# Three groups of loads of the first layer put behind later events, and the post-mixer norms in an order list of their own, in an eight-core decoder trunk

### What does this kernel compute?

```
for l in range(DEPTH):
    hn = rms_norm(x, pre_mix_norm[l])
    z = hn @ w_in[l]                                     # 1024 -> 1792
    q, k, v, xb, gate = jnp.split(z, splits, axis=-1)
    q = rope(q.reshape(B, L, N_Q_HEADS, HEAD_DIM), pos)
    k = rope(k.reshape(B, L, N_KV_HEADS, HEAD_DIM), pos)
    ...                                                  # window-128 attention with sinks -> o_att, nk, nv
    h_seq, hT, nconv = rg_lru(xb, conv0s[l], h0s[l], ...)
    o_lru = h_seq * jax.nn.gelu(gate, approximate=True)
    merged = jnp.concatenate([rms_norm(o_att, attn_out_norm[l]),
                              rms_norm(o_lru, lru_out_norm[l])], axis=-1)
    x = x + rms_norm(merged @ w_out[l], post_mix_norm[l])
    hf = rms_norm(x, pre_ffn_norm[l])
    f = (jax.nn.silu(hf @ w_gate[l]) * (hf @ w_up[l])) @ w_down[l]   # 1024 -> 2816 -> 1024
    x = x + rms_norm(f, post_ffn_norm[l])
```

### What does the change do?

The step lists, the gates of some loads, the granularity of one wait, and the scheduler's settings change; the arithmetic does not.

- A list T takes the post-mixer norm and the pre-FFN norm out of M.
- The evictions `xb` and `gate` of the next input projection wait for the residual update of their own chunk of `F1`, not for that of chunk 7.
- In the first layer: tile 1's x is loaded when the `xb` evictions of tile 0 are done; the first seven FFN weight buffers are loaded when the q projection's third head pair is done; the copies of the old cache (all layers) move from the start of the recurrent branch to the stores behind it; the transposes, not the first matmul, wait for the identity.
- `LEAD_US` gets an addition by tile (0, 1, later), and `HOLD_NS` of VectorE goes from 100 to 0 ns.

```diff
-        self.lists = {"M": [], "L": [], "F": [], "WM": [], "WF": []}
+        self.lists = {"M": [], "T": [], "L": [], "F": [], "WM": [], "WF": []}
...
         self.add("M", "nmm", bank=sums, item=(8,), **behind)
-        self.add("M", "nrs", bank=sums, **behind)
+        self.add("T", "nrs", bank=sums, **behind)
         for si in range(big):
-            self.norm_sums("M", "post1", t, l, si, 8, "s", "m")
+            self.norm_sums("T", "post1", t, l, si, 8, "s", "m")
...
             for si in reversed(range(len(subs_of(t)))):
-                self.norm_apply("M", "post1", t, l, si, 8)
-            self.pre("M", "pre2", t, l, "s", "m")
+                self.norm_apply("T", "post1", t, l, si, 8)
+            self.pre("T", "pre2", t, l, "s", "m")
...
-HOLD_NS = {"PE": 50.0, "DVE": 100.0, "ACT": 150.0, "POOL": 250.0, "SP": 250.0}
+HOLD_NS = {"PE": 50.0, "DVE": 0.0, "ACT": 150.0, "POOL": 250.0, "SP": 250.0}
...
+LEAD_US = {"att": 50, "att0": 340, "att1": 110, "att2": -70, "down": -940, "down0": 1510, "down1": 80,
...
+           "u1": 470, "u2": -220, "v": 130, "v0": 110, "v1": 840, "v2": 420, "xb": -190, "xb0": -140,
+           "xb1": 230, "xb2": 400}
...
+def lead(part, t):
+
+    return LEAD_US.get(part, 0) + LEAD_US.get(part + "012"[min(t, 2)], 0)
...
-            key = (start if late else free[e], late, -tail[e, s.i] - 1000.0 * LEAD_US.get(part_of(e, name, s), 0.0), e, name)
+            key = (start if late else free[e], late, -tail[e, s.i] - 1000.0 * lead(part_of(e, name, s), s.t), e, name)
...
-        def f1_free(q, t, l):
+        def f1_free(q, t, l, c):
...
-                    q.wait_ge(S["res"], S["res"].at(plan.norm_of["post1", *before, si], 7))
+                    q.wait_ge(S["res"], S["res"].at(plan.norm_of["post1", *before, si], c))
...
                 if s.kind == "setup":
                     q.wait_ge(S["init"], S["init"].at())
-                    q.wait_ge(S["d_idn"], S["d_idn"].at())
...
                 elif s.kind == "atr":
                     PT = P[s.bank.bank][:].bitcast(BF16)
+                    q.wait_ge(S["d_idn"], S["d_idn"].at())
...
-                    f1_free(q, t, l)
+                    f1_free(q, t, l, XB0 + c)
...
-                    f1_free(q, t, l)
+                    f1_free(q, t, l, c)
...
                     if n >= nring:
                         q.wait_ge(S["mm"], S["mm"].at(*plan.last_group[ring][n - nring]))
+                    elif ring == "wf":
+                        q.wait_ge(S["mm"], S["mm"].at("qk", 0, 0, 2, big_of(0)))
...
                     w = subs_of(t)[-1][1]
+                    if t == 1:
+                        q.wait_ge(S["xb"], S["xb"].at(0, 0, 3, big_of(0)))
...
                     dma(h0s[:], sth_in[l]).then_inc(S["d_h0"].h, S["d_h0"].tick(l))
-                    dma(sk_old[l], cache_kT[l, :, :, 4:128]).then_inc(S["d_sko"].h, S["d_sko"].tick(l))
-                    dma(sv_old[l], cache_vj[l, 4:128]).then_inc(S["d_svo"].h, S["d_svo"].tick(l))
...
                     dma(hout_s[l], hfin[:, :, :]).then_inc(S["d_hs"].h, S["d_hs"].tick(l))
+                    dma(sk_old[l], cache_kT[l, :, :, 4:128]).then_inc(S["d_sko"].h, S["d_sko"].tick(l))
+                    dma(sv_old[l], cache_vj[l, 4:128]).then_inc(S["d_svo"].h, S["d_svo"].tick(l))
```

More of the change, by code:

```diff
@@ L505 @@
 SET_FIRST = {"Exp": "et", "Tanh": "et", "Ln": "ne", "Sqrt": "s", "Gelu_apprx_tanh": "gt"}
-HOLD_NS = {"PE": 50.0, "DVE": 100.0, "ACT": 150.0, "POOL": 250.0, "SP": 250.0}
+HOLD_NS = {"PE": 50.0, "DVE": 0.0, "ACT": 150.0, "POOL": 250.0, "SP": 250.0}
 TABLE_NS = 1283.0
-LEAD_US = {"lru": 130, "lgate": 150, "pre": -70, "post2": 110, "lrun": 270, "v": 130, "g": 460, "down": -940,
-           "xb": -190, "scores": 260, "pe_gu": -340, "down1": 450, "out": 840, "pre2": -270, "gate": 160,
-           "pe_down": -810, "u": 450, "post1": -40, "qk": -120, "att": 50}
+LEAD_US = {"att": 50, "att0": 340, "att1": 110, "att2": -70, "down": -940, "down0": 1510, "down1": 80,
[11 rows of a table added]
 def part_of(e, name, s):
@@ L1491, in pool_program @@
                 elif s.kind == "pad":
-                    f1_free(q, t, l)
+                    f1_free(q, t, l, 7)
                     if t == 0:
```

### What does the profiler show before the change?

How to read it: one execution, slowest core, us unless ns; L and a number is a source line. 1 busy time by engine, 2 the same in 40 slices (tenths; PEclk the granted TensorE clock), 3 DMA queues, 4 the chain that set the end, 5 groups by cost and what they waited for, 6 DMA issues and landing times.

```text
span 3265.2 us, 59303 instructions; the slowest of 8 cores (3240.6 to 3265.2 us)
## 1 busy us (share of the span) xinstructions
PE 2942.5 (90%) x17592; PEld 1391.1 (43%) x17928; DVE 2047.3 (63%) x4016; ACT 1793.8 (55%) x3209; POOL 735.0 (23%) x1419
## 2 busy tenths in 40 slices
PE   3569999699997899998997989999999999999997
PEld 1234544244453444444443434444444444444443
DVE  2666467594575945769554785666757575767543
ACT  2656356564456654566623666465656565565631
POOL 1112222122221222221222212222222222222221
PEclk8679999799999999998998989999999999999997
DMA  8458889588899688976788879989989889989795
GB/s 152 55 80 130 126 133 134 81 127 117 138 128 125 102 123 127 137 114 99 121 141 158 147 131 146 145 134 135 137 138 140 135 135 145 146 130 145 114 160 110
DMA packets 270881, 417.83 MB, mean 128 GB/s; under 512 B 84656, under 2 KB 88752, under 8 KB 270512
## 3 DMA queue, kind: packets, MB, share of 16 engines
q0 software_dynamic: 208928, 375.67, 77.1%
q1 hardware_dynamic: 61648, 38.35, 5.7%
HBM read 779.52 MB, written 18.12 MB: 244 GB/s over the span
## 4 chain that ended last, share of the span: by engine, by line
PE 62%; DVE 11%; ACT 10%; issue 9%; DMA 5%; SPq 2%; DVEq 0%; ACTq 0%; another core or an unknown queue 0%; POOL 0%; POOLq 0%
PE P L811 62%; ACT L972 3%; SPq L1538 2%; DMA wm<-w_in_u 2%; DVE F L1195 2%; DMA wm<-w_out_u 1%; DVE arena L1195 1%; ACT rstd_l L972 1%; DVE tmpa L1191 1%; DMA yT<-x 1%; DVE tmpa L1344 1%; ACT arena L972 1%; DVE act L1195 1%; DVE H L1191 1%; DVE tmpf L1195 1%
## 5 line engine op out<-in xcount | busy, mean ns | idle before, releaser
L811 PE MATMUL P<-act,wf 128*128 128x512 bf16 (+1 forms) x6883 | 1329.5, 344 | 47.6 <-DVE tmpf L1195 28.9
L811 PEld LDWEIGHTS P<-act,wf 128*128 128x128 bf16 x7040 | 586.9, 98 | 689.6 <-issue 98.6
L811 PE MATMUL P<-act,wm 128*128 128x512 bf16 (+1 forms) x3281 | 664.8, 352 | 85.6 <-DVE tmpa L1191 29.6
L811 PE MATMUL P<-H,wf 128*128 128x512 bf16 (+1 forms) x3444 | 667.7, 345 | 4.4 <-DMA wf<-w_down_u 0.5
L811 PEld LDWEIGHTS P<-act,wm 128*128 128x128 bf16 x3360 | 292.4, 100 | 421.2 <-issue 128.3
L811 PEld LDWEIGHTS P<-H,wf 128*128 128x128 bf16 x3520 | 295.9, 98 | 320.7 <-issue 22.1
L972 ACT ACT_TABLE_LOAD x278 | 356.7, 1283 | 120.6 <-PE P L811 101.2
L1195 DVE SCALAR_TENSOR_TENSOR tmpf<-tmpf,P 128x512 f32<-128x512 f32 (+1 forms) x440 | 259.2, 591 | 256.1 <-ACT tmpf L972 254.3
L972 ACT ACTIVATE tmpf<-P 128x512 f32<-128x512 f32 (+1 forms) x440 | 229.1, 524 | 318.5 <-PE P L811 295.2
L976 ACT COPY F<-P 128x512 f32<-128x512 f32 (+2 forms) x400 | 203.6, 512 | 346.3 <-PE P L811 325.0
L1456 POOL DMA_DIRECT2D wf<-w_gate_u x352 | 186.3, 529 | 682.1 <-PE P L811 650.8
(11 more groups left out here) (114 smaller groups left out, 2720.7 us busy)
## 6 DMA issues: line engine op xcount, KB each, us to landing
wf<-w_gate_u POOLq DMA_DIRECT2D x352, 256.0 KB, 4.9
wf<-w_up_u POOLq DMA_DIRECT2D x352, 256.0 KB, 4.9
wf<-w_down_u POOLq DMA_DIRECT2D x256, 352.0 KB, 6.7
wm<-w_in_u POOLq DMA_DIRECT2D x224, 256.0 KB, 5.4
wm<-w_out_u POOLq DMA_DIRECT2D x128, 256.0 KB, 5.6
yT<-x SPq DMA_DIRECT2D x32, 256.0 KB, 7.7
x<-xT_in SPq DMA_DIRECT2D x24, 256.0 KB, 10.1
rope_sb<-rope SPq DMA_DIRECT2D x12, 512.0 KB, 8.6
```

The costliest lines, as they stand in the source:

```text
L811: return nc.tensor.matmul(out, lhsT=lhsT, rhs=rhs, start=start, stop=stop)
```

### What were the times without the change?

| | |
|---|---|
| median of 3 runs | 3267.5 us (3260.83 to 3279.09) |
| profiled execution: its own time | 3266.18 us |
| its span on the slowest core (core 4) | 3265.2 us; cores 3240.6 to 3265.2 us |
| granted TensorE clock, mean of a core | 0.955 to 0.960 of full speed |
| TensorE busy | 2942.5 us (90%) |
| VectorE / ScalarE / GpSimd busy | 2047.3 us (63%) / 1793.8 us (55%) / 735.0 us (23%) |
| chain that ended last | PE 62%, DVE 11%, ACT 10%, issue 9%, DMA 5%, SyncE's queue 2% |
| TensorE busy in 0-80, 80-160, 160-240, 240-320 us | 23.98, 43.89, 54.40, 75.61 us |
| granted clock in the same four | 0.83, 0.67, 0.73, 1.00 |
| TensorE busy in 400-2000 us | 1456.6 us, clock 0.94 to 0.97 |
| TensorE busy in 2000-3265 us | 1211.2 us |

### What was predicted before the run?

TensorE was taken to bound the kernel, busy 2942.5 of 3265.2 us. From 3267.5 us, 25 for the start and 15 for 400 to 2000 us were subtracted, giving 3227.5, predicted as 3228 us, range 3185 to 3264 us.

### What happened to the run time?

The edit saved 1.7% of the run time.

The changed kernel takes 3206.6 us in the median (four runs), the kernel before in the same set 3264.2 us: 57.5 us less, a ratio of 0.983 with a 95% interval of 0.981 to 0.985. The profiled execution took 3206.04 us; its cores span 3192.0 to 3205.0 us. (Some executions were disturbed on one die, with a lower clock there; every ratio is formed without them, and one experiment is given by its two undisturbed times.)

The account below looks back on a forecast made before the run.

Parts of the forecast that it names:

- nothing behind 2000 us: From 2000 us on: only 54 us of TensorE idle, the kernel's end among them; no gain counted.
- The start, forecast at 25 us: First 240 us: rope ahead of tile 1's x and the states lands by about 30 us; 25 us won.
- the 20.6 us stall of TensorE: At the start: TensorE stands until the first rotated head is evicted at 76.20 us; early rope takes most away.
- the 6.3 us wait for `wm`: At the start: should go with tile 1's x, seven FFN weights and the cache copies off the queues.
- Layers of tiles 0 and 1, forecast at 15 us: 400 to 2000 us: list T and chunkwise release let the next projection run beside the norms; 15 us, wide spread.
- the 84 us named: 400 to 2000 us: TensorE's waits of 29.9, 28.6 and 25.2 us for two norms' squares and w_out; a fifth won.
- the 25.2 us wait for `w_out`: 400 to 2000 us: one of three TensorE waits of which together a fifth, 15 us, was counted as won.
- The way to the other side: Redrawn orders fit worse, norm and w_out waits grow 45 us against 25 won: 3288 us; over 0.5% slower at 0.09.
- The clock: TensorE's low-clock stretches, down to 0.67 in the first 240 us, named as winnable; no term of their own.

### Why was the prediction right in its total and wrong in its terms?

The kernel was forecast at 3228 us (3185 to 3264) and took 3206.6 us: 57.5 us faster where 39.5 were forecast.

The main cause of the outcome is that the norms behind tile 0's output projection stand in a list of their own and that the head starts of all parts were set anew for it; only together do they make the kernel faster. With every engine's new order kept and every moved load and copy put back as before, the kernel took 3211.7 us, so the orders carry 52.5 of the 57.5 us. Without the list (and the chunkwise wait) it took 3274.5 us, 68 us more than the changed one; with the list and the old head starts 3363.4 us, 157 us more; with new head starts for the list's two parts alone 3269.7 and 3274.1 us. The chunkwise wait alone, taken out with the orders kept, gave 3211.0 us, 4 us or nothing.

In three layers of tiles 0 and 1, FFN stretches and the layer ends between them, core 5 needed 1259.4 us before and 1234.9 us after. Without the list it needed 1277.4 us: TensorE was idle for 106.3 instead of 75.7 us, and busy 12.0 us longer at a lower clock. With the list and only its own two head starts new it needed 1270.3 us: the layer ends were as short of idle time as in the changed kernel (27.3 and 28.9 us), but it was paid in the FFN stretches (71.1 and 46.8 us). Which entries of the table do it, and what the change of `HOLD_NS` adds, was not tried.

That the total came out inside the range is in part luck. 25 of the 40 us were forecast for the moved loads and copies, which gave 5 us or nothing, and 15 for the list and the new orders, which gave some 52.

*Where the time is.* The prediction put the gain before 240 us and at the layer ends of tiles 0 and 1, and nothing behind 2000 us. The places were right: 15.9 and 24.5 us on core 5. "Nothing" behind was too low: from tile 2's layer 1 to the end core 5 needs 14.7 us less, and in the mean of six cores 10.6 us (1010.7 to 1000.1). Without the list this part needs as little, 1001.1 us; with the old head starts and the list it needs 1009.8 us, and 1011.0 us where the list's two parts alone have new ones. So it comes with the new head starts and `HOLD_NS`, and not from the list.

*The start, forecast at 25 us.* This step failed. It said that rope, issued early, would end the 20.6 us stall of TensorE, and that only some of it would be given back by the states that now come behind tile 1's x. Rope did go out at 7.3 us, and the 6.3 us wait for `wm` did fall, to 0.9 us. But TensorE waits for VectorE there, and VectorE runs the decoding tokens' convolution, which needs those states, ahead of the next rotation: the states landed 34.5 us after their issue at 51.7 us, and the stall grew to 33.6 us. With the states ahead of tile 1's x the kernel took 3192.9 us and the stall was 5.0 us. The row of the stall named VectorE, not rope. What VectorE itself had waited for was 21.2 us for those states and only then 14.0 us for rope:

```profile
56.28 0.98 DVE L1259 TENSOR_SCALAR arena<-xs,prm_sb 128x64 f32<-128x64 f32 x4 [21.17 <-DMA xs<-stc]
...
75.36 0.01 DVE L1344 LOAD_MASK_SELECT tmpa<-P  x1 [13.99 <-DMA rope_sb<-rope]
```

The 15.9 us that are won before tile 0's first FFN on core 5 have another source, the orders: with the moved loads and copies as before, this FFN starts 4.6 us earlier still (218.7 us). 6.8 us of the 15.9 lie ahead of the last group of the output projection's matmuls (201.0 to 194.1 us) and 9.1 us behind it. They do not need the list either: without it the FFN starts at 225.1 us, with 32 matmuls of tile 1's projection ahead of it, where there are 56 in the changed kernel and 64 in the one before.

*Layers of tiles 0 and 1, forecast at 15 us.* The direction was right, and the next projection did come to run beside the norms: it starts 2.2 us behind the output projection instead of 19.7 us. The term was too small, 24.5 us over three layers on core 5 (and a fifth of the 84 us named would have been 17). That overlap is not enough by itself, as the kernel with only two new head starts has it too and gains nothing. Another part was counted only at the start, the place of the cache copies. Put back behind the states in all layers they cost 16.4 us in the whole kernel (3223.0 us): a `w_out` load of 256 KB then takes 25.8 us to landing instead of 8.0 us, and TensorE waits 38.3 instead of 7.0 us for it in 400 to 2000 us. The prediction had the 25.2 us wait for `w_out`, one of them of 14.3 us, as a matter of order, and did not ask what filled the DMA engines at that moment.

*The way to the other side*, orders that fit worse, at 3288 us: it did not come about in the changed kernel, but with the old head starts it is real and larger than named, 3363.4 us.

*The clock* was named as lost time without a term. On core 5, 23.2 of the 56.8 us are less busy time for the same matmuls (2964.9 to 2941.8 us). At the layer ends the granted clock is 0.83 to 0.90 instead of 0.78 to 0.79. So an idle microsecond closed there returns more than itself.

### What carries over to other kernels?

When a list scheduler with tuned priorities gets a new list, the old priorities are not a neutral start: here neither the list nor the new table alone made the kernel faster, so judge them together. When a transfer is said to free an engine, read on in that engine's own order to what it will wait for next, and move a load's whole chain of successors with it. A wait for a weight load that is several times its usual landing time is a question about what else was issued in the 20 us before, and a large copy that nobody waits for is the first suspect; where it is moved to, see which loads it meets next.

### What did the runs show of the hardware?

A load of short runs is slow out of proportion to its size. `xs` is 96 KB, in 8192 runs of three floats (12 bytes). At the start it took 34.5 us to land beside tile 1's x and the FFN weights in the changed kernel, where the 256 KB loads of the same 60 us took 8.7 to 21.1 us in the median of their kind; it took 21.8 us beside tile 0's x, and 40.4 us in the kernel before, beside both tiles' x and the cache copies, but 20.4 us with the same transfers put back in the changed kernel's orders, so the number of other loads does not settle it alone. The issue of `h0s` (32 KB), right behind it, held SyncE's queue, and all that stood behind it, for 13.5 to 33.0 us in six of the kernels. Whether that is its own cost or that of the short runs ahead of it is not shown. The Trainium skill, page "DMA: Bandwidth & Descriptors", section "Specifications", gives 512 B as the smallest transfer that runs at line rate; these times go the same way, and no run here changed the length of the runs.

TensorE's clock fell in both long waits that were cut out. In the changed kernel's stall at the start the granted clock was 0.50 from 60 to 90 us, and 1.00 in the 13 us before it. In the kernel before, 10 us in which TensorE waits for `w_out` (610 to 620 us, core 4) were granted half speed, the 1.2 GHz level; in the changed kernel the same output projection has no such wait (600 to 610 us, core 2):

```profile
610.00:620.00 10.00, 2.41 (x13) 1.28 (x14) 0.00 (x0) 0.23 (x1) 0.00 (x0) 0.50 0.22 48
```

```profile
600.00:610.00 10.00, 9.92 (x71) 4.93 (x72) 3.56 (x6) 7.29 (x17) 1.59 (x3) 1.00 0.99 159
```

The Trainium skill, page "TensorE: Matmul & The Clock Gate", section "Part 1: The HAM clock gate", tells of a block that watches how busy TensorE is and lets its clock through at half or full rate; the two rows agree, 0.50 after idling and 1.00 in dense work.
